# A residual addition in front of the recurrence on VectorE, in a four-layer hybrid decoder

**Profile.** How to read it: one execution, slowest core, us unless ns; L and a number is a source line. 1 busy time by engine, 2 the same in 40 slices (tenths; PEclk the granted TensorE clock), 3 DMA queues, 4 the chain that set the end, 5 groups by cost and what they waited for, 6 DMA issues and landing times.

```text
span 2791.8 us, 41416 instructions; the slowest of 8 cores (2784.5 to 2791.8 us)
## 1 busy us (share of the span) xinstructions
PE 2670.9 (96%) x14208; PEld 1386.7 (50%) x14208; DVE 1682.8 (60%) x1574; ACT 1351.1 (48%) x1562; POOL 1037.2 (37%) x1236
## 2 busy tenths in 40 slices
PE   5999999999999999999999999999999999999995
PEld 2444455555444455556544445555644444555562
DVE  2774377842788337873388725786258852687525
ACT  3662157622666236662367514665137641567312
POOL 1321045620565305541065522563125650365302
PEclk9999999999999999999999999999999999999997
DMA  8755336483365944566246592655616578245513
GB/s 146 114 87 97 60 59 115 92 135 69 67 116 105 164 88 84 102 116 122 46 83 120 100 182 40 112 97 106 123 31 121 99 132 151 54 87 103 109 34 114
DMA packets 129673, 277.85 MB, mean 100 GB/s; under 512 B 61760, under 2 KB 66880, under 8 KB 128960
## 3 DMA queue, kind: packets, MB, share of 16 engines
q0 software_dynamic: 54160, 182.74, 42.3%
q1 hardware_dynamic: 75312, 92.47, 11.6%
HBM read 407.19 MB, written 37.32 MB: 159 GB/s over the span
## 4 chain that ended last, share of the span: by engine, by line
PE 81%; DVE 7%; issue 4%; ACT 4%; DMA 1%; POOL 1%; DVEq 0%; ACTq 0%; POOLq 0%; SPq 0%
PE ps L292 74%; PE ps L317 6%; DVE xc L595 2%; PE ps L304 2%; DVE tx L567 1%; DMA xb_a<-xch 1%; DVE xblk L539 1%; DVE tx L560 1%; ACT xr L400 1%; ACT xc L424 1%; DVE pb L582 0%; ACT xo L376 0%; ACT av L469 0%; ACT L469 0%; ACT xc L426 0%
## 5 line engine op out<-in xcount | busy, mean ns | idle before, releaser
L292 PE MATMUL ps<-xb_b,wring 128*128 128x384 bf16 x6144 | 1019.2, 326 | 1.2 <-DVE ub L617 1.2
L292 PE MATMUL ps<-xb_a,wring 128*128 128x512 bf16 x4096 | 909.8, 381 | 69.3 <-DVE xblk L539 31.3
L292 PEld LDWEIGHTS ps<-xb_b,wring 128*128 128x128 bf16 x6144 | 598.6, 98 | 404.5 <-issue 5.8
L292 PEld LDWEIGHTS ps<-xb_a,wring 128*128 128x128 bf16 x4096 | 399.5, 98 | 562.1 <-issue 90.2
L595 DVE SCALAR_TENSOR_TENSOR xc<-xr,parT,xc 128x1072 f32<-128x1072 bf16 (+1 forms) x192 | 264.3, 1376 | 282.6 <-ACT xc L426 151.3
L727 POOL DMA_DIRECT2D wring<-wall x320 | 183.8, 581 | 492.9 <-PE ps L292 449.2
L292 PE MATMUL ps<-pb,wring 128*128 128x384 bf16 (+1 forms) x1280 | 248.3, 350 | 4.4 <-DVE pb L582 3.7
L317 PE MATMUL ps<-wo,mb 128*128 128x512 bf16 x1088 | 247.5, 382 | 3.2 <-DVE mb L691 3.2
L292 PE MATMUL ps<-qb,wring 128*128 128x384 bf16 (+1 forms) x1280 | 245.8, 348 | 0.0
L753 POOL TENSOR_SCALAR stat<-stat 128x1 f32<-128x1 f32 x68 | 23.6, 346 | 594.8 <-ACT xo L376 594.8
L686 DVE SCALAR_TENSOR_TENSOR cc<-cc,ps 128x1024 f32<-128x1024 f32 (+3 forms) x36 | 41.8, 1162 | 262.6 <-PE ps L292 262.6
(11 more groups left out here) (98 smaller groups left out, 2995.8 us busy)
## 6 DMA issues: line engine op xcount, KB each, us to landing
wring<-wall POOLq DMA_DIRECT2D x320, 512.0 KB, 11.4
xres<-xblk SPq DMA_DIRECT2D x51, 512.0 KB, 3.2
xblk<-xres SPq DMA_DIRECT2D x51, 512.0 KB, 7.3
xblk<-xtok SPq DMA_DIRECT2D x17, 512.0 KB, 7.8
y<-xblk SPq DMA_DIRECT2D x17, 512.0 KB, 3.0
wo<-wout POOLq DMA_DIRECT2D x16, 512.0 KB, 22.6
gbt<-gb SPq DMA_DIRECT2D x4, 1024.0 KB, 39.2
xb_b<-xch POOLq DMA_DIRECT2D x3, 768.0 KB, 23.2
```

The source lines that it names most:

```text
L292: ins = e.matmul(ps[:, n % 8, 0:N], wring[:, un % NSLOT, half, k, :], src[:, k, t * N:(t + 1) * N], start=(k == 0), stop=(k == NCH - 1))
```

**Starting point.**

| | before |
|---|---|
| median of 3 runs | 2790.26 us (2789.6 to 2791.26) |
| the profiled execution, its time | 2793.38 us |
| its span on the slowest core | 2791.8 us (all cores 2784.5 to 2791.8) |
| TensorE busy | 2670.9 us (96%) |
| VectorE busy | 1682.8 us (60%) |
| ScalarE busy | 1351.1 us (48%) |
| GpSimd busy | 1037.2 us (37%) |
| mean granted TensorE clock by core | 0.990 to 0.995 |
| longest chain | PE 81%, VectorE 7%, issue 4%, ScalarE 4% |

**Computes.**

```python
# per layer, x: tokens x 1024
z = x @ w_in + b_in                       # eight parts of 1024 columns
xr, gr, cb, cc, ch, gc, g_rnn, g_conv = split(z)
xr_c = causal_dwconv(xr, conv4_w) + conv4_b          # width 4
r = sigmoid(xr_c @ w_rg_a + b_a)          # block-diagonal, 8 blocks of 128
i = sigmoid(xr_c @ w_rg_x + b_x)
a = exp(-8 * r * softplus(-lam))
h_t = a_t * h_{t-1} + sqrt(1 - a_t^2) * i_t * xr_c_t
y_rnn  = (h * silu(gr)) @ w_rnn_out
y_conv = (cb * causal_dwconv(cc * ch, conv3_w) * silu(gc)) @ w_conv_out   # width 3
m   = sigmoid(g_rnn) * y_rnn + sigmoid(g_conv) * y_conv
out = m @ w_out
x   = layernorm(ALPHA * x + out) * ln_g + ln_b
```

**Modification.** In each stage VectorE calls `residual` directly behind the taps, and `chain` after it. Both functions stay as they are. With c = 0 nothing changes its place.

```diff
                     ins.then_inc(d_cv, 1)
+                    residual(h, block_at(h, c))
                     if c > 0:
                         chain(h, c - 1)
-                    residual(h, block_at(h, c))
 
                     e.wait_ge(ev["cc"], EV[(h, "cc", c, NT[odd] - 1)])
```

**Predicted.** The prediction took TensorE, busy for 96% of the span, to bound the kernel. 2790.3 - 31.3 us of residual waits = 2759.0, and about 1 us more for GpSimd's copies gave 2758 us, range 2746 to 2772.

**After the run.** Change in run time: +0.47%.

The changed kernel takes 2804.36 us (median of 4 runs, 2802.68 to 2805.59) against 2790.66 us of before (2789.6 to 2791.26). The ratio is 1.0047, with a 95% interval of 1.0035 to 1.0059: slower by 0.5%. The forecast was 2758 us.

What follows compares the result with a forecast made beforehand.

Steps and rivals of the forecast that it cites:

- it waited 31.3 us for the residual in the even halves: Stages with c > 0 of three even halves: TensorE waits 21 times, 1.49 us each, for the residual addition.
- the residual could run as soon as the taps end: Even stage: the residual's input is ready, so it would start at about 1455.9 instead of 1461.95.
- The slack: Even stage: the residual would end near 1457.1, six microseconds before TensorE wants its two PSUM banks.
- The recurrence moves back by 1.3 us: VectorE, after the residual: recurrence 1.3 us later, absorbed by ScalarE's idle time, convolution's product on time, 31.3 us gone nearly whole.
- GpSimd's copy for the gates would come earlier: GpSimd's bf16 copy: 5.3 us of TensorE waits over eight times, probably earlier as the scan moves back, about 1 us gained.
- the odd halves would lose nothing: Odd halves: TensorE busy for 237.92 of 240 us, holding none of the residual wait, with nothing to be won.
- The prediction's rival: Odd halves: later recurrence reaches TensorE in 28 stages, 34 us lost against 31 gained, 2793 us; within 0.2% had 0.04.
- The gain in the even halves: Even halves: TensorE's 31.3 us of waits for the residual should go nearly whole.

**Why the prediction was wrong.**

The main cause of the slower time: in the odd halves the new order puts VectorE's product `pb`, the end of the recurrence, behind the first pass of GpSimd's layer norm affine. `pb` grew from 1982 to 2872 ns on average, the convolution's product `ub` behind it came up to 2.1 us later than with a `pb` that nothing held up, and TensorE waited 36.5 us for it in these halves, against 1.2 us before. That lost 37 us there, against 23 us gained in the even halves. With the affine held until `pb` is made, and nothing else altered, the changed kernel took 2750.95 us instead of 2804.36.

- That TensorE bounds the kernel, and that it waited 31.3 us for the residual in the even halves, was right. So was it that the residual could run as soon as the taps end. The slack was over-read: with TensorE ready for the banks at 1461.85 us (1463.31 less its wait of 1.46), the residual's new end near 1457.1 is 4.7 us ahead and not six, which changes nothing. The change took that wait away. With the new order in the even halves alone the kernel took 2767.75 us, 23 us less than before.
- "The recurrence moves back by 1.3 us ... and the convolution's product after the recurrence starts when it did before", so that the delay stays off the path: this is the step that failed. It took VectorE's durations from the old order and added them up in the new one. From the start of the taps to `ub` it was 11.80 us in an odd stage before the change and 14.10 us after it, with the same operations. The first product of the recurrence grew by 0.98 us, the last by 1.32 us.
- That GpSimd's copy for the gates would come earlier was right (2.9 us nearer to the taps' start), and it was held to be harmless; TensorE's wait for it barely moved, from 5.3 us to 4.4. But the copy makes the first of two collisions in a row. In the old order the scan held a one-element GpSimd operation for 2.13 us, and the copy behind it, until the first product of the recurrence was long done. In the new order GpSimd works on beside the residual, and the copy begins 0.02 us ahead of that product, which takes 2.33 us instead of 1.35. The affine of an odd stage begins at the same distance from the taps' start in both kernels, 10.6 us, when ScalarE's scaling is done. `pb` began 8.6 us behind that start before, ahead of the affine. Now it begins at 10.75 us, 1.2 us of it from the residual and 1.0 us from the lengthened product, and so 0.14 us behind the affine. That with a short first product `pb` would have been first again (9.8 us) is worked out from these times and was not run by itself: making the copy earlier also moved the affine.
- That the odd halves would lose nothing, TensorE being busy for 237.92 of 240 us there, was wrong: a full TensorE doesn't say how little slack its feeders have. In the new order, a stage with 12.02 us from taps to `ub` took 27.84 us, and one with 14.10 us took 29.89, so there the 2 us came through whole. Over the 24 odd stages in which the residual moved the loss was 37 us, 1.5 us each. Nor did these halves hold none of the wait for the residual: most odd stages of the old order took 28.1 us, with the first gates, which need the residual's banks, starting 0.15 us after its end, and with the new order and the affine held all but one took 27.8 to 27.9. That brought 5 us: 2763 us with the new order everywhere and the affine held in the odd halves, against 2767.75 with the new order in the even halves alone.
- The prediction's rival named this place: 28 stages times 1.21 us, 34 us lost in the odd halves against 31 gained, 2793 us. The stages in which the residual moved are 24 and not 28, as an odd half has no output block with c = 7; that would make it 29 us lost. 2793 us is within 0.2% of before, an outcome that had 4 chances in 100; the one that came, slower by over 0.2%, had 3. Measured were 37 us lost and 23 gained. Its reason, the recurrence's shift of 1.21 us as such, is not the cause. With the shift kept and the affine held back there was no loss in these halves.
- The gain in the even halves was over-sized too, 31.3 forecast and 23 measured, as a copy of 16 elements in a row, ahead of `pb`, took 1357 ns under the affine instead of 633, and TensorE waited 12 us more for `ub` there. With the affine held back the kernel took 2751 us, 40 us less than before: about 35 of them in the even halves, and the 5 in the odd ones. That this is more than the 31.3 us forecast comes without that copy's delay and with the odd halves' share.

The Trainium skill, page "SBUF — State Buffer", says in its section "Who interferes with whom" that a VectorE instruction with two SBUF inputs contends with a GpSimd instruction that reads SBUF, and in its section "Summary: rules for kernel authors" that of two such instructions the second one to issue fully blocks until the first finishes. The trace agrees: `pb` reads two tensors from SBUF and ended 1.21 us after the affine's pass did, and the residual, with one SBUF and one PSUM input, took 1.21 to 1.22 us all 68 times, beside the affine too. Read with the timeline, this rule raises the question which of the two starts first in the new order.

**What to carry to other kernels.**

When operations change places on VectorE, don't carry their durations over. List which operations take both inputs from SBUF, or are copies and one-input products like the small copy and the first tap here (1975 ns beside the affine, 1116 without), and look for the GpSimd operation that begins just before each of them in the new order, with the lengthened ones counted in: one collision can decide who is first in the next. What was long under GpSimd behind the critical product may become long ahead of it.

If the place is bad, hold GpSimd's long elementwise work behind the product that others wait for: here one wait turned a loss of 14 us into a gain of 40. Such a wait can have a price of its own. Here it made each passage from an even half to an odd one 1.2 to 1.6 us longer, and TensorE waited 8.5 us for `pb` instead of 3.7. And ask of a stage in which the main engine is full how far its feeders are from holding it up, before putting it down as safe.

**What the runs showed of the hardware.**

- A copy of 128x16 elements on VectorE took 0.17 us alone and 2.00 us when GpSimd's affine had begun 1.05 us before it. It ended at 1469.36 us, 0.03 us after the affine's pass (1469.33): the wait is for the rest of the other's operation, so it doesn't scale with one's own size.
- It goes both ways. A one-element GpSimd operation took 0.19 us in the new order and 2.13 us under the scan in the old one, and the affine's second pass took 2.35 us before and 3.28 us when it began with `pb` under way.
- A collision has a price only on the path. The recurrence's first product was as long with the affine held back (2.34 us) as in the changed kernel (2.33), and the odd stage was at its shortest, 27.84 us, all the same.
